# The last four output chunks of each feed-forward taken in two token parts, in a hybrid decoder step

## The chip, the cores and the metric

One Trainium2 chip, one of its cores. The metric is the device time of one execution, in microseconds (us). The kernel before was run three times: 1607.17, 1608.97 and 1611.85 us, median 1608.97. One further execution was recorded by the profiler; all rows below are from it.

## What is computed

The reference is one inference step of a decoder of two layers, for a prompt of 512 tokens and a sample group of 8 sequences with 4 new tokens each. Layer 0 has retention and a spatial-gating MLP, layer 1 native sparse attention; after each comes a gated feed-forward with a causal depthwise convolution. Every sub-layer stands between two RMS norms, and the normed output is added to the residual:

```python
def rms_norm(x, g):
    xf = x.astype(jnp.float32)
    y = xf * lax.rsqrt(jnp.mean(xf * xf, -1, keepdims=True) + EPS)
    return y.astype(x.dtype) * g
# at the end of a feed-forward, with o its output:
#   x = x + rms_norm(o, g_ffn_post)        then, in layer 0, the mixer of layer 1 takes
#   h = rms_norm(x, g_mix_pre)
# and in layer 1, x is the output (y_prompt, y_sample)
```

D_MODEL is 1024, D_FF 2816. A norm needs the mean of squares over all 1024 features of a token, so over all output chunks of the feed-forward, but of no other token.

## The kernel before

Activations are held with features on the 128 partitions and T = 544 tokens as columns (32 sample tokens, then 512 of the prompt), as DC = 8 chunks of 128 features: `xT` is the residual stream, `y` the output of a sub-layer. A product in float32 is made of three in a faster type: each operand is split in a high and a low part (`hH`, `hL` for the normed input, `aH`, `aL` for the gated activations, `wH`, `wL` for a unit of weights). ScalarE makes the high part of a unit (`split_hi`), VectorE the low one (`split_lo`), and a unit's low part releases its products on TensorE. Weights come unit by unit through two slots of `raw`, loaded by SP's queue in the order of `unit_plan`.

A feed-forward runs in two halves of the hidden features, each with 11 units in (up-projection, convolution, GELU, gate) and 8 units out, one for each output chunk m of 128 features. In the second half VectorE adds the chunk to `y` (L2285), ScalarE squares it into a scratch tile, and TensorE sums the squares over features in four column groups at once (L844, L1205: `mean_d` gives the mean). A product over a chunk is 11 x 3 x 2 matmuls, the last 2 being the two halves of 272 tokens (L714 written straight for chunks 0 and 1, L1150 in a hardware loop for chunks 2 to 7).

End of layer 0: `expanded_norms` (TensorE from L844 and L851, VectorE L1951 to L1983) gets the second norm without waiting for the residual: it sums x squared, x times gy and gy squared beside the chunks, in `ffn`, and makes both roots from them. Then VectorE scales `y` (L1969), adds to `xT` (L1975; three of eight chunks on GpSimd, L2563), scales for the next norm (L1983) and subtracts to get `hL` (L1909), chunk by chunk; ScalarE copies `hH`. The next work is the first input projection of layer 1, token units O_IN and O_IN + 1 (two halves of the features of the same 512 output columns): 8 k-chunks x 4 token tiles x 3 matmuls of 512 columns (L725), with `sample_products` (L761) for the 32 sample tokens. Each such pair is followed by the next one, whose low split stands on VectorE behind two memsets (L2344, L2345) and the sample rows (L2157, L2160).

End of layer 1: square sum, root (ScalarE), reciprocal (VectorE, L1904), `spread_rstd` (TensorE copies the factor to all partitions, L879), `residual(7)` (L1995, L1999), then per chunk five transposes on TensorE (L683), copies to `yout` on ScalarE, and stores by SP (L673, L674) after chunks 4, 7 and 8. `stay_busy` (L888) issues filler matmuls.

Each engine runs its own list in program order; semaphores tie them together.

## Time and profile before

| | |
|---|---|
| median of three runs | 1608.97 us (1607.17 to 1611.85) |
| profiled execution, span | 1612.0 us |
| TensorE busy | 1567.7 us, 97% |
| VectorE busy | 836.5 us, 52% |
| ScalarE busy | 690.7 us, 43% |
| GpSimd busy | 229.9 us, 14% |
| last product of layer 0's feed-forward to first token product | 717.8 to 732.3 us |
| last product of layer 1's feed-forward to the end | 1590.6 to 1612.0 us |

Times in rows are us from the span's start. The span is that of one execution, 3.0 us above the median of the runs. Busy time of TensorE counts pipelined matmuls that overlap each other, so the pace of products is read from the distance of their starts or from the chain's pieces, not from the duration of one. PE is TensorE's matmuls, PEld its weight loads, DVE VectorE, ACT ScalarE, POOL GpSimd, SP the queue of SyncE.

### The profile page before, as it was taken

How to read it: one execution, taken by the hardware profiler on the slowest of the kernel's cores; microseconds unless marked ns; L12 is line 12 of the kernel's file. 1: busy time of each engine (PE TensorE's matmuls, PEld its weight loads, DVE VectorE, ACT ScalarE, POOL GpSimd, SP SyncE). 2: the span in 40 equal slices, each digit the busy share in tenths (PEclk: the TensorE clock that was granted, in tenths of full speed). 3: DMA queues.
4: the chain of work that ended last, by engine and by line, in shares of the span. 5: the costliest groups of instructions: out<-in, count | busy, mean ns of one | idle time of the engine just before them, and what ended most of it. 6: DMA issues, size and time to landing. Idle time of an engine off the chain costs nothing.

```text
span 1612.0 us, 29956 instructions
## 1 busy us (share of the span) xinstructions
PE 1567.7 (97%) x12323; PEld 1401.0 (87%) x12323; DVE 836.5 (52%) x1359; ACT 690.7 (43%) x1311; POOL 229.9 (14%) x574
## 2 busy tenths in 40 slices
PE   8999999999999999998999999999989999999998
PEld 7799989699999999996677566667989999999997
DVE  4855452655532555568234676743585552355523
ACT  5222134555532545432323565655545552355522
POOL 3000001300000000002013444422020000000001
PEclk9999999999999999999999899999999999999999
DMA  7322337023233332322344400033203324233231
GB/s 229 101 81 81 100 80 188 17 83 101 62 95 96 86 97 62 95 70 80 114 132 92 150 9 2 1 119 78 79 27 92 90 60 116 79 96 87 63 86 56
DMA packets 180274, 138.38 MB, mean 86 GB/s; under 512 B 11408, under 2 KB 164272, under 8 KB 180112
## 3 DMA queue, kind: packets, MB, share of 16 engines
q1 hardware_dynamic: 172288, 113.26, 24.4%
q0 software_dynamic: 7888, 23.79, 5.1%
q8 instruction: 64, 1.05, 0.3%
q14 instruction: 34, 0.28, 0.1%
HBM read 128.21 MB, written 13.01 MB: 88 GB/s over the span
## 4 chain that ended last, share of the span: by engine, by line
PE 89%; DVE 6%; ACT 2%; issue 1%; POOL 1%; DMA 0%; POOLq 0%; ACTq 0%; DVEq 0%
PE gemm L1150 42%; PE gemm L714 18%; PE gemm L725 9%; PE misc L683 6%; PE gemm L1290 3%; PE misc L1321 2%; PE misc L888 1%; DVE hL L1909 1%; PE misc L1426 1%; PE gemm L888 1%; PE misc L761 1%; DVE y L1983 1%; DVE y L1969 1%; PE misc L844 1%; PE misc L1315 0%
## 5 line engine op out<-in xcount | busy, mean ns | idle before, releaser
L1898 DVE TENSOR_TENSOR wL<-raw,wH 128x2048 fp32r<-128x2048 f32 (+1 forms) x106 | 219.6, 2072 | 151.0 <-ACT wH L1460 150.8
L1150 PE MATMUL gemm<-hH,wH 128*128 128x272 f32 x1280 | 268.5, 291 | 0.2
L1150 PE MATMUL gemm<-hH,wL 128*128 128x272 f32 x1280 | 264.8, 288 | 0.0
L1150 PE MATMUL gemm<-hL,wH 128*128 128x272 f32 x1280 | 264.0, 288 | 0.0
L1460 ACT ACTIVATE wH<-raw 128x2048 fp32r<-128x2048 f32 (+2 forms) x110 | 185.9, 1690 | 74.0 <-PE gemm L725 37.5
L1150 PEld LDWEIGHTS gemm<-hH,wH 128*128 128x128 f32 x1280 | 200.6, 188 | 6.1 <-issue 4.1
L1150 PEld LDWEIGHTS gemm<-hL,wH 128*128 128x128 f32 x1280 | 201.1, 188 | 0.0
L1150 PEld LDWEIGHTS gemm<-hH,wL 128*128 128x128 f32 x1280 | 199.9, 189 | 0.0
L2262 DVE SCALAR_TENSOR_TENSOR conv<-up,rows_t,conv 128x560 f32<-128x560 f32 x88 | 70.6, 802 | 208.2 <-ACT conv L1460 208.2
L1460 ACT ACTIVATE up<-gemm 128x32 f32<-128x32 f32 (+2 forms) x264 | 66.0, 324 | 175.0 <-PE gemm L1150 153.7
L714 PE MATMUL gemm<-hH,wH 128*128 128x272 f32 (+1 forms) x624 | 132.6, 294 | 0.9 <-issue 0.6
L714 PE MATMUL gemm<-hL,wH 128*128 128x272 f32 (+1 forms) x624 | 129.3, 289 | 0.0
L714 PE MATMUL gemm<-hH,wL 128*128 128x272 f32 (+1 forms) x624 | 129.2, 288 | 0.0
L1150 PE MATMUL gemm<-aH,wH 128*128 128x272 f32 x528 | 110.3, 290 | 0.0
L1150 PE MATMUL gemm<-aL,wH 128*128 128x272 f32 x528 | 109.0, 288 | 0.0
L1150 PE MATMUL gemm<-aH,wL 128*128 128x272 f32 x528 | 109.0, 287 | 0.0
L714 PEld LDWEIGHTS gemm<-hH,wH 128*128 128x128 f32 (+1 forms) x624 | 97.6, 188 | 6.2 <-issue 4.8
L2605 POOL COPY tail<-up 128x2 f32<-128x2 f32 x88 | 16.4, 187 | 605.2 <-ACT up L1460 605.2
L725 PE MATMUL gemm<-wH,hH 128*128 128x512 f32 x224 | 92.0, 411 | 6.7 <-DVE hL L1909 4.1
L714 PEld LDWEIGHTS gemm<-hL,wH 128*128 128x128 f32 (+1 forms) x624 | 98.1, 188 | 0.1
L714 PEld LDWEIGHTS gemm<-hH,wL 128*128 128x128 f32 (+1 forms) x624 | 97.3, 188 | 0.1
L725 PE MATMUL gemm<-wH,hL 128*128 128x512 f32 x224 | 89.3, 399 | 0.0
(416 smaller groups left out, 2725.5 us busy)
## 6 DMA issues: line engine op xcount, KB each, us to landing
raw<-in_f_w_in SPq DMA_DIRECT2D x88, 512.0 KB, 4.9
raw<-in_f_w_out SPq DMA_DIRECT2D x32, 704.0 KB, 4.6
raw<-in_e_w_in SPq DMA_DIRECT2D x12, 1024.0 KB, 5.1
raw<-in_o_w_in SPq DMA_DIRECT2D x10, 1024.0 KB, 5.1
raw<-in_e_w_out SPq DMA_DIRECT2D x4, 1024.0 KB, 6.1
raw<-in_o_w_out SPq DMA_DIRECT2D x16, 256.0 KB, 6.7
pages<-in_cache_cmp POOLq DMA_DIRECT2D x10, 256.0 KB, 4.1
xin<-in_x_prompt SPq DMA_DIRECT2D x4, 512.0 KB, 6.5
```

Source lines behind the costliest of these rows:

```text
L683: ins = pe.transpose(out, in_, ident[base:base + k, base:base + k])
L714: ins = pe.matmul(gemm[c % 2][0:m, n, 0:TH], w, x[:, k, n * TH:(n + 1) * TH], start=(n_k == 0 and part == 0), stop=(n_k == nk - 1 and part ...
L725: ins = pe.matmul(token_bank(u, t), x, w, start=(k == 0 and part == 0), stop=(k == DC - 1 and part == 2))
L761: ins = pe.matmul(b4[32 * q:32 * q + 32, :], xs[:, 4 * part + q, :], raw[:, u % 2, q * 512:(q + 1) * 512], start=(part == 0), stop=(part = ...
L888: pe.matmul((b7 if bank is None else bank)[:, 0:P], ident[:, :], ident[:, :], start=True, stop=True)
L1150: ins = pe.matmul(gemm[odd][:, n, 0:TH], w, x[:, k, n * TH:(n + 1) * TH], start=(k == 0 and part == 0), stop=(k == nk - 1 and part == 2))
L1290: ins = pe.matmul(slot[:, g2, 0:keys], qTs[j][half, r, rows], (ksT, kwT)[br][half, j, 0:keys], start=True, stop=True)
L1321: ins = pe.matmul(misc[64 * g2:64 * g2 + 64, 2 + grp % 2, r * P:(r + 1) * P], kvN[:, 1 + kt, (2 * br + 3) * 256 + g * HD:(2 * br + 3) * 25 ...
L1460: order(act.activation(out, in_, func, **kw), sem_)
L1898: order(dve.tensor_tensor(unit_view(wL, u), unit_view(raw, u), unit_view(wH, u).bitcast(F32), ALU.subtract), lo_ready)
L2262: order(dve.scalar_tensor_tensor(conv[:, j, :], U[:, j, 1:1 + CW], w[:, 17:18], conv[:, j, :], ALU.mult, ALU.add))
L2605: order(pool.tensor_copy(tail[:, e % 2, 32 * j:32 * j + 2], U[:, j, UW - 2:UW]))
```

## The change

The 544 tokens are split in two parts: part 0 has the 32 sample tokens and the first 256 of the prompt (288 columns), part 1 the other 256. In the second half of each feed-forward output chunks 0 to 3 are made whole as before, all written straight; chunks 4 to 7 are made for part 0 first and then for part 1, so their four weight units are held to the end (two in the slots, two in new tiles that lie on buffers which the feed-forward has finished with). Squares of all chunks are kept (`squares`, in the place of `hL`), and each part's are summed at once by `sum_part`. The expanded norms of layer 0 are dropped: the second norm of each part takes squares of the updated `xT`. The sums, spreads, residuals and fills of part 0 stand between products of part 1; in layer 0 those of part 1 stand between the token products of part 0 (`first_tokens` replaces the first two token units). VectorE does all the adds to `xT`; GpSimd's are dropped at the ends of both feed-forwards. In layer 1 the turns of part 0 stand between the products of chunk 7, and the stores are made per part. The diff, cut to what is run at these places:

```diff
+WHOLE = 4
+PARTS = ((0, 288, 72), (288, 256, 64))
...
-                units.append(("ffn_out", layer, (half, m), 1))
+                units.append(("ffn_out", layer, (half, m), 2 if half and m >= WHOLE else 1))
...
+            y_rows = o["y_prompt"][0].rearrange("(t p) d -> p t d", p=P)
+            for m0, m1 in ((0, 4), (4, 8)):
+                sp.wait_ge(out_ev, m1)
+                cols = slice(m0 * P, m1 * P)
+                sp.dma_start(y_rows[:, 0:2, cols], yout[0][:, 1:3, cols]).then_inc(out_stored, 16)
+                sp.dma_start(o["y_sample"].rearrange("b s d -> (b s) d")[:, cols], yout[0][0:NS, 0, cols]).then_inc(out_stored, 16)
             for m0, m1 in ((0, 4), (4, 7), (7, 8)):
-                sp.wait_ge(out_ev, 2 * m1)
+                sp.wait_ge(out_ev, DC + m1)
                 cols = slice(m0 * P, m1 * P)
-                sp.dma_start(o["y_prompt"][0].rearrange("(t p) d -> p t d", p=P)[:, :, cols], yout[:, 1:NT, cols]).then_inc(out_stored, 16)
-                sp.dma_start(o["y_sample"].rearrange("b s d -> (b s) d")[:, cols], yout[0:NS, 0, cols]).then_inc(out_stored, 16)
-            sp.wait_ge(out_stored, 16 + 96)
+                sp.dma_start(y_rows[:, 2:4, cols], yout[1][:, :, cols]).then_inc(out_stored, 16)
+            sp.wait_ge(out_stored, 16 + 16 * 7)
...
+            def sum_part(i, p):
+                first, _, w = PARTS[p]
+                pe.wait_ge(part_squared, RH + i + 1)
+                for m in range(DC):
+                    for q in range(4):
+                        at = first + q * w
+                        ins = pe.matmul(part_sums(p)[32 * q:32 * q + 32, :], mean_d[:, :], squares[:, m, at:at + w], start=(m == 0), stop=(m == DC - 1))
+                order(ins, part_summed)
+            def spread_part(i, p):
+                w = PARTS[p][2]
+                pe.wait_ge(part_rec, RH + i + 1)
+                for q in range(4):
+                    ins = pe.matmul(part_scale(p)[:, q * w:(q + 1) * w], spread[:, q, :], rr[:, 0:w], start=True, stop=True)
+                order(ins, part_spread)
...
+            def late_product(layer, m, p, k0=0, k1=FH):
+                u, c = (F0 if layer == 0 else F1) + 2 * FH + DC + m, late_chunk(layer, m, p)
+                if k0 == 0:
+                    if p == 0:
+                        unit(u)
+                    take_slot(c)
+                wh, wl = unit_view(wH, u), unit_view(wL, u)
+                for k in range(k0, k1):
+                    cols = slice(k * P, k * P + P)
+                    for part, (w, x) in enumerate(((wh, aH), (wh, aL), (wl, aH))):
+                        ins = pe.matmul(gemm[c % 2][:, p, 0:PARTS[p][1]], w[:, cols], x[:, k, part_of(p)],
+                                        start=(k == 0 and part == 0), stop=(k == FH - 1 and part == 2))
+                if k1 == FH:
+                    order(ins, gemm_done)
+            def first_tokens():
+                u = O_IN
+                unit(u)
+                for k in range(DC):
+                    if k == 4:
+                        sample_products(u, xsO)
+                        u = O_IN + 1
+                        unit(u)
+                    pe.wait_ge(h_ready, DC * 3 + k + 1)
+                    for t in range(1, 3):
+                        ins = token_products(u, k, t)
+                        if k == DC - 1:
+                            order(ins, gemm_done)
+                    if k in (1, 6):
+                        sum_part(2 if k == 1 else 3, 1)
+                    elif k in (3, 7):
+                        spread_part(2 if k == 3 else 3, 1)
+                sample_products(u, xsO)
+                for c in (FIRST_CHUNK[O_IN], FIRST_CHUNK[O_IN] + 1):
+                    take_slot(c)
+                for k in range(DC):
+                    u = O_IN + k // 4
+                    pe.wait_ge(h_ready, DC * 4 + k + 1)
+                    for t in range(3, NT):
+                        ins = token_products(u, k, t)
+                        if k == DC - 1:
+                            order(ins, gemm_done)
+                    if k == 3:
+                        order(ins, part_done)
...
+            def turn_out(p, m):
+                n = p * DC + m
+                pe.wait_ge(part_x, RH + DC * (2 + p) + (m + 1 if p else DC))
+                if n >= 2:
+                    pe.wait_ge(out_ev, n - 1)
+                at = 0
+                for t in ((0, 1, 2), (3, 4))[p]:
+                    w = NS if t == 0 else P
+                    ins = turn(misc[0:w, m % 2, at:at + P], xT[:, m, tile_start(t):tile_start(t) + w])
+                    at += P
+                order(ins, out_turned)
...
+                for m in range(WHOLE, DC):
+                    late_product(layer, m, 0)
+                late_product(layer, 4, 1, 0, 4)
+                sum_part(4 * layer, 0)
+                late_product(layer, 4, 1, 4)
+                spread_part(4 * layer, 0)
+                late_product(layer, 5, 1)
                 if layer == 0:
-                    expanded_norms(n, FIRST_CHUNK[O_IN] - 1, sqf)
+                    late_product(layer, 6, 1, 0, 4)
+                    sum_part(1, 0)
+                    late_product(layer, 6, 1, 4)
+                    spread_part(1, 0)
+                    late_product(layer, 7, 1)
                     return
-                square_sum(n, DC - 1, sqf)
-                stay_busy(6)
-                spread_rstd(n)
+                late_product(layer, 6, 1)
+                for k in range(0, FH, 4):
+                    turn_out(0, k // 2)
+                    turn_out(0, k // 2 + 1)
+                    late_product(layer, 7, 1, k, min(k + 4, FH))
+                turn_out(0, 6)
+                turn_out(0, 7)
+                sum_part(5, 1)
+                stay_busy(8, gemm[0][:, 0, :])
+                spread_part(5, 1)
+                stay_busy(6, gemm[0][:, 0, :])
+                for m in range(DC):
+                    turn_out(1, m)
+                    if m < DC - 2:
+                        stay_busy(2, gemm[0][:, 0, :])
...
+            def part_root(i, p):
+                act.wait_ge(part_summed, RH + i + 1)
+                if i:
+                    act.wait_ge(part_rec, RH + i)
+                activate(rq[:, 0:PARTS[p][2]], part_sums(p), ACT.Sqrt, part_rooted, bias=eps[:, 0:1])
+            def part_square(m, p):
+                activate(squares[:, m, part_of(p)], y[:, m, part_of(p)], ACT.Square, part_squared if m == DC - 1 else None)
+            def part_square_x(s, p):
+                for m in range(DC):
+                    act.wait_ge(part_x, RH + DC * s + m + 1)
+                    activate(squares[:, m, part_of(p)], xT[:, m, part_of(p)], ACT.Square, part_squared if m == DC - 1 else None)
+            def part_fill(fill, p):
+                for k in range(DC):
+                    act.wait_ge(ht_ready, DC * (fill - 2) + k + 1)
+                    activate(hH[:, k, part_of(p)], y[:, k, part_of(p)], ACT.Copy, h_hi)
...
+                for m in range(WHOLE, DC):
+                    if m < DC - 1:
+                        split_hi(first + 2 * FH + DC + m + 1)
+                    late_square(m, 0)
+                part_root(4 * layer, 0)
+                late_square(4, 1)
                 if layer == 0:
-                    expanded_roots(n)
+                    part_square_x(0, 0)
+                    late_square(5, 1)
+                    split_hi(O_IN)
+                    part_root(1, 0)
+                    late_square(6, 1)
+                    part_fill(3, 0)
+                    late_square(7, 1)
+                    split_hi(O_IN + 1)
+                    part_root(2, 1)
+                    part_square_x(1, 1)
+                    part_root(3, 1)
+                    part_fill(4, 1)
+                    return
+                late_square(5, 1)
+                late_square(6, 1)
+                for m in range(6):
+                    take_out(0, m)
+                late_square(7, 1)
+                take_out(0, 6)
+                take_out(0, 7)
+                part_root(5, 1)
+                for m in range(DC):
+                    take_out(1, m)
...
+            def part_reciprocal(i, p):
+                w = PARTS[p][2]
+                dve.wait_ge(part_rooted, ROOTED_AFTER + i + 1)
+                if i:
+                    dve.wait_ge(part_spread, RH + i)
+                order(dve.reciprocal(rr[:, 0:w], rq[:, 0:w]), part_rec)
+            def part_residual(i, s, p, gain):
+                dve.wait_ge(part_spread, RH + i + 1)
+                for k in range(DC + 1):
+                    if k < DC:
+                        order(dve.scalar_tensor_tensor(y[:, k, part_of(p)], y[:, k, part_of(p)], gains[:, k, gain:gain + 1],
+                                                       part_scale(p), ALU.mult, ALU.mult), part_y)
+                    if k:
+                        dve.wait_ge(part_y, RH + DC * s + k)
+                        order(dve.tensor_tensor(xT[:, k - 1, part_of(p)], xT[:, k - 1, part_of(p)], y[:, k - 1, part_of(p)], ALU.add), part_x)
+            def part_fill(i, s, fill, p, gain):
+                dve.wait_ge(part_spread, RH + i + 1)
+                dve.wait_ge(part_x, RH + DC * (s + 1))
+                for k in range(DC + 1):
+                    if k < DC:
+                        order(dve.scalar_tensor_tensor(y[:, k, part_of(p)], xT[:, k, part_of(p)], gains[:, k, gain:gain + 1],
+                                                       part_scale(p), ALU.mult, ALU.mult), ht_ready)
+                    if k:
+                        dve.wait_ge(h_hi, DC * fill + k)
+                        order(dve.tensor_tensor(hL[:, k - 1, part_of(p)], y[:, k - 1, part_of(p)], hH[:, k - 1, part_of(p)].bitcast(F32), ALU.subtract), h_ready)
+                    if p == 0 and k in (4, 8):
+                        order(dve.tensor_copy(xsO[:, k - 4:k, :], y[:, k - 4:k, 0:NS]), xs_ready)
...
+                def late_sum(m, p):
+                    c = late_chunk(layer, m, p)
+                    dve.wait_ge(gemm_done, c + 1)
+                    order(dve.tensor_tensor(y[:, m, part_of(p)], y[:, m, part_of(p)], gemm[c % 2][:, p, 0:PARTS[p][1]], ALU.add), evacuated[c % 2])
+                for m in range(WHOLE, DC):
+                    if m < DC - 1:
+                        split_lo(first + 2 * FH + DC + m + 1)
+                    late_sum(m, 0)
+                post, pre = (NORM_GAIN[3], NORM_GAIN[4]) if layer == 0 else (NORM_GAIN[7], None)
+                part_reciprocal(4 * layer, 0)
+                late_sum(4, 1)
+                part_residual(4 * layer, 2 * layer, 0, post)
+                late_sum(5, 1)
+                if layer == 0:
+                    part_reciprocal(1, 0)
+                    split_lo(O_IN)
+                late_sum(6, 1)
+                if layer == 0:
+                    part_fill(1, 0, 3, 0, pre)
+                late_sum(7, 1)
+                if layer == 0:
+                    split_lo(O_IN + 1)
+                part_reciprocal(2 if layer == 0 else 5, 1)
+                part_residual(2 if layer == 0 else 5, 2 * layer + 1, 1, post)
+                if layer == 0:
+                    part_reciprocal(3, 1)
+                    part_fill(3, 1, 4, 1, pre)
```

## Rows read from the trace of the kernel before

**Rows 1.** The page: shares of the chain that ended last, by engine.
```profile
PE 89%; DVE 6%; ACT 2%; issue 1%; POOL 1%; DMA 0%; POOLq 0%; ACTq 0%; DVEq 0%
```
**Rows 2.** The chain around layer 0's last chunks: start us, us, what.
```profile
682.28 0.37 PE misc L1205 x8
682.65 8.50 PE gemm L1150 x66
...
718.13 0.48 PE misc L851 x16
```
**Rows 3.** TensorE's timeline: start us, us, what, count, [idle before].
```profile
732.26 0.47 PE L725 MATMUL gemm<-wH,hH 128*128 128x512 f32 x1 [4.12 <-DVE hL L1909]
...
748.67 1.07 PE L761 MATMUL misc<-raw,xsO 128*32 128x512 f32 x8 [2.15 <-DVE xsO L1988]
...
762.17 0.40 PE L725 MATMUL gemm<-wH,hL 128*128 128x512 f32 x1
762.40 0.40 PE L725 MATMUL gemm<-wH,hH 128*128 128x512 f32 x1
```
**Rows 4.** Stretches: from:to, length, busy of five engines, granted clock, DMA share, GB/s.
```profile
732.20:736.10 3.90, 3.84 (x10) 3.05 (x11) 3.90 (x4) 0.37 (x1) 0.00 (x0) 0.56 0.02 4
746.50:753.20 6.70, 4.55 (x18) 2.97 (x18) 5.86 (x9) 2.57 (x2) 4.32 (x6) 0.75 0.59 185
...
918.00:928.00 10.00, 8.05 (x76) 5.21 (x76) 7.19 (x24) 4.55 (x16) 4.38 (x8) 1.00 0.33 106
```
**Rows 5.** The chain through layer 1's last chunks to the last copy.
```profile
1520.89 8.25 PE gemm L714 x66
...
1582.09 8.47 PE gemm L1150 x66
...
1594.11 1.18 PE misc L879 x8
...
1605.50 0.69 PE misc L683 x5
...
1607.35 0.49 ACT yout L1460
```
**Rows 6.** VectorE's timeline at the end of layer 0.
```profile
720.33 1.00 DVE L1951 RECIPROCAL rr<-rq 128x136 f32<-128x136 f32 x1 [0.99 <-ACT rq L1460]
...
749.02 1.34 DVE L2344 MEMSET kvN<- 128x1536 f32 x1 [0.49 <-issue]
...
754.23 2.27 DVE L1898 TENSOR_TENSOR wL<-raw,wH 128x2048 fp32r<-128x2048 f32 x1
763.40 0.33 DVE L2373 TENSOR_TENSOR rt<-kvN,cosO 128x160 f32<-128x160 f32 x1 [6.90 <-ACT kvN L1460]
763.64 0.32 DVE L2373 TENSOR_TENSOR rt<-kvN,sinO 128x160 f32<-128x160 f32 x1
```
**Rows 7.** ScalarE's timeline beside layer 0's last chunks.
```profile
700.80 0.66 ACT L1460 ACTIVATE conv<-y 128x544 f32<-128x544 f32 x1 [5.75 <-DVE y L2285]
...
702.01 1.37 ACT L1460 ACTIVATE wH<-raw 128x1408 fp32r<-128x1408 f32 x1
```
**Rows 8.** TensorE's timeline in the attention of layer 1: an idle of 1.87 us.
```profile
920.64 0.66 PE L683 MATMUL misc<-ident_sb,pr 128*128 128x128 f32 x4 [1.87 <-POOL pr L2677]
```
**Rows 9.** The page: loads of the output weights, KB each, us to landing.
```profile
raw<-in_f_w_out SPq DMA_DIRECT2D x32, 704.0 KB, 4.6
```
**Rows 10.** The last two stores: line, KB, us from issue to landing.
```profile
out_y_prompt<-yout SPq DMA_DIRECT2D x1, 256.0 KB, 3.6
...
out_y_sample<-yout SPq DMA_DIRECT2D x1, 16.0 KB, 2.9
```
**Rows 11.** VectorE's timeline in the last residual of layer 1.
```profile
1595.33 1.47 DVE L1995 SCALAR_TENSOR_TENSOR y<-y,gains,misc 128x544 f32<-128x544 f32 x2 [1.29 <-PE misc L879]
1596.72 0.72 DVE L1999 TENSOR_TENSOR xT<-xT,y 128x544 f32<-128x544 f32 x1
1597.36 1.46 DVE L1995 SCALAR_TENSOR_TENSOR y<-y,gains,misc 128x544 f32<-128x544 f32 x2
```

## What the change is predicted to do

> **What bounds the kernel now.** I read the page's chain of work that ended last, then that chain in order of time, then the timelines of the two places that the change touches. TensorE's work is 89% of the chain [rows 1], so time can come out only where it idles, runs filler or is slowed, at the ends of the two feed-forwards. End of layer 0: a whole output chunk (66 products of 272 columns) takes 8.50 us, a square sum 0.37 [rows 2]. After the last chunk the chain runs through norms on VectorE. TensorE idles 4.12 us before the first token product and 2.15 before the second sample product [rows 3], each time followed by half clock (0.56 and 0.75 granted over the stretches) [rows 4]. End of layer 1: from the last product to the end of the span lie 21.4 us of sums, spreads, filler and turns [rows 5]. I count from the start of output chunk 4 of the second half, called 0. In layer 0 that is 682.65 [rows 2], and the first product of the third token unit starts at 762.40 [rows 3]: 79.75 us. In layer 1 it is 1582.09 less three chunks with their sums (8.47 + 0.37 each), 1555.6, which is 56.4 us before the end of the span [rows 2, 5].
>
> **Ahead of 0.** Three square sums leave each layer: 3 x 0.37 = 1.1 us each [rows 2]. Chunks 2 to 7 of the second half also leave TensorE's loop. Chunks 0 and 1, written straight, take 8.25 us, those in the loop 8.47 to 8.50 [rows 2, 5]: 0.25 a chunk, so 0.5 for chunks 2 and 3. Together 1.6 a layer. The expanded sums leave VectorE and ScalarE in layer 0; both waited for TensorE there [rows 6, 7], worth nothing.
>
> **Prices of narrower instructions.** Product: 8.25/66 = 125 ns at 272 columns, 227 at 512 [rows 3], 0.43 ns a column. A first-part chunk (33 of 288) is 4.35 us, a second-part one (33 of 256) 3.90. VectorE steps, start to start: 0.64 (add) and 0.69 (scale) at 544 columns [rows 11], 0.24 at 160 [rows 6]; between them 0.37 and 0.42 at 288, 0.34 and 0.39 at 256. ScalarE: 0.66 at 544 columns, 0.49 at 384 [rows 5, 7]; so 0.42 and 0.40. Reciprocal: 1.00 at 136 columns [rows 6], no other width shown, so 0.5 (by columns) to 1.0; I take 0.55. Square sums: 16 instructions of 136 columns in 0.48 us, 30 ns each, less than the 57 their columns alone would stream [rows 2]. The sum of a part is 8 x 4 matmuls in two passes, 64 instructions of 72 or 64 columns. Bounds 1.0 us (by columns) and 2.9 (46 ns each, as in the 0.37 rows); I take 30 ns, 1.92 us, the nearest row, in which the groups overlap and not the columns seem to set the pace. The Trainium skill (TensorE: Matmul & The Clock Gate, section "Wait — 56ns, not 53.3ns?") speaks against this change here: start to start never falls below about 25 ns, however few the columns. By that floor a sum could not fall below 1.6 us, and the total would be some 1 us lower; no row here has so few columns. Spread: 8 instructions of 136 columns in 1.18 [rows 5]; 1.05 here.
>
> **Layer 0, step by step.** The weights of chunk 5 are split 4.42 after 0 (add 0.72, square 0.66, wH 1.37 [rows 7, 11], wL 2.27 x 1408/2048, or 1.6 [rows 6]), needed at 4.35: 0.1 lost. Those of 6 and 7 have 0.4 to 0.5 in hand, and the load of chunk 7, issued at 4.4 and landing in 4.6 [rows 9], 0.6; cover that, if gone, costs its lateness, at most 1. First parts end 17.55. 12 products, sum to 20.9, 21 products, spread to 24.4, chunk 5 to 28.3, 12 of chunk 6 to 29.7. VectorE runs the residual of part one from 24.45, 8 x (0.42+0.37), to 30.75; the last square ends 31.2. **TensorE waits 1.5 us**, sums to 33.55, ends chunk 6 at 36.0. ScalarE has the token unit's hi split (1.91) ahead of the root, VectorE reciprocal and lo split (2.27) ahead of the fill: 33.5, 33.95, 34.5, 36.8. Fill from 37.2 at 0.88 a chunk (scale, 0.09 waiting for ScalarE's copy, subtract) and sample copies: 44.9. Queued behind it is the last add of part two, though its chunk ended at 41.0. TensorE does two k of tokens 1 and 2 (6 x 0.227 each) to 43.9 and **waits for squares to 45.7**, 1.8. Sum to 48.0, two k to 50.75, spread 51.8; the second token unit's lo split and the reciprocal end beside it. Residual to 57.7, squares 58.15; TensorE, after sample products and three k, **waits 1.4**. Sum 60.5, last k, spread 62.9, fill of part two: first chunk ready 64.3, then 48 token products (10.9) to 75.4. VectorE ends that fill at 69.95. Behind it stand the drain (0.5), two memsets and the sample rows (5.2 from 749.02 to 754.23), and only then the lo split of the third token unit (2.27) [rows 6]: 77.85. Before, that split ended at 756.5, six us ahead of its use; now **TensorE waits 2.45**. 78.0 against 79.75: 1.75 gained, 3.35 with what lies ahead of 0.
>
> So the stall of 4.12 is not removed but cut in pieces: two residuals, two fills and two splits form one chain with the sums, and what is late next is VectorE. POOL no longer adds three of the eight chunks, so VectorE makes 16 half adds where it made 5 whole. POOL's loads behind the barrier start some 4 us later, 4 us ahead of the ropes that need them: covered. TensorE's drain at the barrier falls into the wait of 1.8.
>
> **The clock.** Idle of 4.12 and 2.15 us was followed by half clock, idle of 1.87 at 920 was not: the clock is at full there [rows 3, 4, 8]. A stretch costs its missing clock: 0.44 x 3.90 and 0.25 x 6.70, both 1.7 us [rows 4]. Before has two of them inside its 79.75; after has waits of 1.5, 1.8, 1.4 and 2.45. Bounds: none, 0, and four, 6.8. I take one, for the wait of 2.45, nearest to the 2.15. Layer 0 nets 3.35 - 1.7 = 1.65.
>
> **Layer 1.** As in layer 0 to 28.3; chunk 6 to 32.2, residual of part one done 30.75. Six of its eight turns (0.41 a chunk, by 5 in 0.68 [rows 5]) stand inside chunk 7: 38.6. Two more turns to 39.4, squares 39.5, sum 41.5; root and reciprocal are done 42.3, but 16 filler matmuls hold the spread to 44.15. Residual of part two 5.85, to 50.05; last turn and take 51.05. One store, not two: 2.9 to 3.6 to landing [rows 10] and 0.4: 54.4 to 55.1 against 56.4, I take 1.65 gained, 3.25 with 1.6. The cover pays little: sum, spread and turns put into the products (5.5 us) give back most of what the tail loses.
>
> **Sum.** 1.65 + 3.25 = 4.9 us of the profiled 1612.0, taken off the median of 1608.97: 1604.0, rounded.
>
> **Rivals.** (A) The cover holds in full: VectorE keeps up, and layer 0 is TensorE's work alone: products 33.0, 4 sums 7.7, 4 spreads 3.4, samples 2.0, 96 token products 21.8, so 67.9, a gain of 11.85 + 1.6; with layer 1, 1592.3. For: the products need no norm. Against: the steps of the chain above are VectorE's own [rows 6]. Chance 0.1. (B) No half clock in layer 0, and sums near their low bound: 3.35 + 3.25 = 6.6, and up to 2.8 more (3 x 0.92): 1599.6 to 1602.4; I take 1601. For: 1.87 us without a drop. Against: 30 ns is what the rows have for the same instruction. Chance 0.22. (C) Half width does not bring half the time on VectorE. Residuals and fills put 64 of its steps on layer 0's chain and 16 on layer 1's, most waiting for another engine or for the step before. At 0.06 us a step above the interpolated values the 4.9 are gone; at 0.12 it is 1613.6, slower than before. For: no row has 256 or 288 columns, and a new wait stands at each step of the fills. Against: in before's last residual the same alternation runs without gaps (1.46 for two scales, 0.71 for the add after them) [rows 11]. Chance 0.1. Forecast: 0.58.
>
> **How the numbers follow.** Forecast 1604.0, own range 1601.5 to 1608. Sums (1.0 to 2.9, three on layer 0's chain), reciprocals (0.45 each) and further stretches (1.7 each) move it; more of this lies above than below. Range for 8 in 10: 1598 to 1609.5, which leaves out A and most of C. What a measurement can tell from no change is about 0.3%, 4.8 us. Below 1604.15: A, most of B (0.2) and 0.2 of the forecast, 0.50. Above 1613.8: the worse part of C, 0.08. Within: 0.42.
>
> **What would show it.** Idle of TensorE before the second, third and fourth sum of layer 0, 1.4 to 1.8 us each, ended by ScalarE's squares; 2.4 before the third token unit, ended by wL; 64 sum instructions in 1.9 us; VectorE nearly without gaps from 24 to 78 after 0; 15 us from the last product to the end in layer 1. Wrong if the third unit's wL is ready ahead of TensorE, if a sum takes about 1 us, if half-width steps differ by over 0.05 us from 0.42/0.37, or if more than one stretch at half clock stands in layer 0.

## The result, and the profile after

The changed kernel takes 1599.15 us (median of four runs, 1595.89 to 1600.99) against 1608.91 for the kernel before beside it: ratio 0.9918, interval 0.9898 to 0.9938. That is 9.8 us faster, where 4.9 were forecast. The profiled execution has a span of 1594.2 us (1612.0 before).

First the two places, measured as in the prediction: a place is the stretch from the start of output chunk 4 (called 0) to the first product of the third token unit in layer 0, and to the end of the span in layer 1. Below is the chain in order of time at the end of layer 0 (start us, us, what); the origin 0 is 678.86.

```profile
654.10 24.76 PE gemm L750 x198
678.86 4.40 PE gemm L933 x33
...
698.15 1.14 PE misc L911 x64
699.29 2.68 PE gemm L933 x21
701.97 0.86 PE misc L919 x8
...
704.15 0.42 DVE y L2093
704.58 0.37 DVE xT L2097
...
708.95 0.81 ACT squares L1574 x3
709.76 0.21 issue
709.97 1.90 ACT wH L1574
...
712.12 0.60 DVE rr L2086
712.72 1.09 DVE wL L2067
...
718.60 0.37 DVE hL L2109
718.97 0.14 DVE xsO L2111
...
722.22 0.34 DVE y L2485
```

Compare with [rows 2, 6]. The chain went through TensorE's products and one fill on VectorE. From 702.85 on it now goes back and forth between VectorE and the engines that it waits for: residual of part one (steps of 0.42 and 0.37), squares and a split on ScalarE, a split and a fill on VectorE, the late add at 722.22, and the same again for part two with its sums and spreads. VectorE is busy for 39.5 of the 50.2 us from 702.83 to 753.07. A sum of a part (L911) is 1.14 us long, a spread (L919) 0.86. The first line is three whole chunks with no square sum between: 8.25 us each.

TensorE's timeline, the instructions that it idled before (start, us, what, [idle before and what ended it]):

```profile
709.81 1.21 PE L911 MATMUL misc<-squares,mean_d 128*32 128x72 f32 x64 [1.65 <-ACT squares L1574]
...
723.05 1.10 PE L911 MATMUL misc<-squares,mean_d 128*32 128x64 f32 x64 [1.24 <-ACT squares L1574]
727.64 1.10 PE L919 MATMUL misc<-rr,spread_sb 128*128 128x64 f32 x8 [0.55 <-DVE rr L2086]
...
735.20 1.10 PE L911 MATMUL misc<-squares,mean_d 128*32 128x64 f32 x64 [1.11 <-ACT squares L1574]
740.29 0.47 PE L761 MATMUL gemm<-wH,hH 128*128 128x512 f32 x1 [0.58 <-DVE hL L2109]
```

These answer to the 4.12 and 2.15 us of [rows 3]. The first product of the third token unit starts at 753.11, after an idle of 1.5 ended by `wL` (waits by releaser: us in total, times, longest):

```profile
PE gemm L761 <- DVE wL L2067: 1.5, 1, 1.5
```

So the place is 74.25 us, against 79.75 before. Its stretches (from:to, length, busy of five engines, granted clock, DMA share, GB/s) are all at the full clock, unlike [rows 4]:

```profile
678.86:709.80 30.94, 29.27 (x282) 28.60 (x281) 15.21 (x27) 10.50 (x19) 0.00 (x0) 1.00 0.30 94
709.80:727.60 17.80, 15.79 (x214) 13.70 (x214) 12.96 (x24) 8.66 (x15) 0.00 (x0) 1.00 0.00 1
727.60:753.11 25.51, 22.26 (x168) 16.58 (x168) 19.74 (x41) 11.85 (x23) 4.45 (x6) 1.00 0.46 125
```

The chain at the end of layer 1, from its chunk 4:

```profile
1541.88 4.40 PE gemm L933 x33
...
1573.65 0.66 PE misc L719 x6
1574.31 1.40 PE gemm L933 x12
...
1580.48 1.10 PE misc L911 x64
1581.58 1.98 PE gemm L982 x16
1583.56 0.84 PE misc L919 x8
...
1590.54 0.72 ACT yout L1574 x2
```

1541.88 to the end at 1594.2 is 52.3 us, against 56.4. The gains of the profile are thus 5.5 us in layer 0, 4.1 in layer 1, and what three fewer square sums bring ahead of each place: from the start of chunk 0 to that of chunk 4 it takes 33.1 us (from 645.73 and from 1508.74) where it took 34.7 (from 647.95 and from 1520.89), so 1.6 a layer, 12.7 in all. The spans differ by more (17.8). Their mean granted clock was 0.996 and 0.990, which is 6 and 16 us lost to half clock, most of that difference outside the places.

### The profile page after: what moved, and what is told of

Read it like the earlier page. It is cut to its first block, busy times and chain, and to the rows that moved or that the text cites. A ratio compares the mean times of both kernels' runs of the same rounds, so it can differ in the third digit from the quotient of the medians.

```text
span 1594.2 us, 30277 instructions
## 1 busy us (share of the span) xinstructions
PE 1550.8 (97%) x12493; PEld 1392.5 (87%) x12493; DVE 823.4 (52%) x1392; ACT 690.0 (43%) x1329; POOL 217.9 (14%) x568
## 4 chain that ended last, share of the span: by engine, by line
PE 88%; DVE 6%; ACT 2%; issue 2%; POOL 1%; DMA 1%; POOLq 1%; ACTq 0%; DVEq 0%
PE gemm L1244 37%; PE gemm L750 20%; PE gemm L761 8%; PE misc L719 6%; PE gemm L933 3%; PE gemm L1418 2%; PE misc L1449 2%; PE misc L982 1%; PE gemm L982 1%; PE misc L1554 1%; PE misc L797 1%; DVE hL L2078 1%; PE misc L1443 1%; PE misc L1092 0%; ACT wH L1574 0%
## 5 line engine op out<-in xcount | busy, mean ns | idle before, releaser
L2067 DVE TENSOR_TENSOR wL<-raw,wH 128x2048 fp32r<-128x2048 f32 (+1 forms) x102 | 213.1, 2089 | 152.9 <-ACT wH L1574 152.8
L1574 ACT ACTIVATE wH<-raw 128x2048 fp32r<-128x2048 f32 (+2 forms) x106 | 180.5, 1703 | 77.9 <-PE gemm L761 40.4
L2458 DVE SCALAR_TENSOR_TENSOR conv<-up,rows_t,conv 128x560 f32<-128x560 f32 x88 | 70.6, 802 | 207.9 <-ACT conv L1574 207.9
L2820 POOL COPY tail<-up 128x2 f32<-128x2 f32 x88 | 16.2, 184 | 605.2 <-ACT up L1574 605.2
L761 PE MATMUL gemm<-wL,hH 128*128 128x512 f32 x224 | 87.9, 392 | 0.0
L2891 POOL TENSOR_SCALAR pr<-pr,rscale,gN 128x128 f32<-128x128 f32 (+3 forms) x128 | 76.5, 608 | 72.7 <-DVE rscale L2619 72.5
L1574 ACT ACTIVATE y<-gemm 128x544 f32<-128x544 f32 x32 | 20.0, 625 | 144.8 <-PE gemm L1244 75.3
```

The lines of the kernel that those rows point to most:

```text
L761: ins = pe.matmul(token_bank(u, t), x, w, start=(k == 0 and part == 0), stop=(k == DC - 1 and part == 2))
L1574: order(act.activation(out, in_, func, **kw), sem_)
L2067: order(dve.tensor_tensor(unit_view(wL, u), unit_view(raw, u), unit_view(wH, u).bitcast(F32), ALU.subtract), lo_ready)
L2458: order(dve.scalar_tensor_tensor(conv[:, j, :], U[:, j, 1:1 + CW], w[:, 17:18], conv[:, j, :], ALU.mult, ALU.add))
L2891: order(pool.tensor_scalar(part, part, rscale[:, n % 4, g2:g2 + 1], gN[:, qt + 1, at:at + 1], ALU.mult, ALU.mult), scaled)
```

## Experiments

**The same kernel again.** The changed kernel was run twice more, unedited, each time on another chip.

> The changed kernel again, for one chip with the others. Theory: 13 us under before (ratio 0.992), of which layer 0's place (from output chunk 4 to the first product of the third token unit) has 74.3 us against 79.75, layer 1's (from chunk 4 to the end) 52.3 against 56.4, and 1.6 lie ahead of each. Rival: the gain is mostly a chance of the clock in the profiled executions; then the ratio would be nearer 0.996 and the two lengths would differ from those by several us.

1601.17 us against 1613.10, ratio 0.9933 (0.991 to 0.9956); places 74.25 and 52.3 us.

> The changed kernel beside the filled one, on the same chip. Theory: layer 0's place 74.25 us and layer 1's 52.3 again, since no wait in them depends on a transfer; the time 3.5 to 4.5 us above the filled kernel. Rival (what the two later edits bring lies within the spread of the half-clock stretches elsewhere): the difference is under 1.5 us.

1600.49 against 1612.05, ratio 0.9931 (0.9916 to 0.9946); places 74.23 and 52.3; 2.9 us above the filled kernel (below), less than the theory's 3.5 to 4.5 and more than the rival's 1.5. The places of the changed kernel repeat to 0.05 us from chip to chip while single executions of one kernel spread over 5 us and more, so edits are best judged by the places. Those of the kernel before repeat less well (see layer 1 alone, below).

**Is the 0.25 us a chunk the loop's?** The kernel before, with the loop over chunks 2 to 7 of the second half written out:

```diff
+                    if half:
+                        for m in range(2, DC):
+                            unit(u1 + m)
+                            feature_chunk(u1 + m, 0, FH, aH, aL)
+                            square_sum(n, m - 1, sqf)
+                        break
```

> The kernel before with output chunks 2 to 7 of each second half written straight and not in TensorE's hardware loop; nothing else. Theory: a chunk falls from 8.50 to 8.25 us, 12 chunks, 3.0 us faster (ratio 0.998). Rival: the 0.25 us belong to something that the chunks in the loop meet anyway (waits for the split, the queue of weight loads), and the time stays as before.

1611.98 against 1613.10, ratio 0.9993 (0.998 to 1.0007): no difference that the times can show, though the theory's 0.998 is at the edge. The chain decides:

```profile
654.74 8.25 PE gemm L714 x66
663.00 0.37 PE misc L844 x8
663.37 8.45 PE gemm L714 x66
...
689.83 8.50 PE gemm L714 x66
```

The chunk with no sum ahead takes 8.25, the straight chunks behind a sum 8.45 to 8.50. The 0.2 follows the square sum and not the loop; in the changed kernel, where no sum stands between them, chunks 2 and 3 take 8.25 too. A sum costs 0.37 + 0.2 = 0.57 us. Ahead of 0 stand three sums, but only chunks 2 and 3 behind a sum: 1.1 + 0.4 to 0.5, the 1.6 of the rows. The prediction had the total right and put its 0.5 down to the wrong cause.

**Layer 1 alone.** Layer 0 as before, layer 1 as changed:

```diff
-                units.append(("ffn_out", layer, (half, m), 2 if half and m >= WHOLE else 1))
+                units.append(("ffn_out", layer, (half, m), 2 if layer and half and m >= WHOLE else 1))
```

> The kernel before in layer 0, the changed one at the end of layer 1 alone (two parts, straight chunks, stores in two parts). Theory: 4.1 us at the place and 1.6 ahead of it, 5.7 us under before (ratio 0.9965), with layer 0's place as before, 79.75 us and with its two stretches at half clock. Rival: the end is no better cut in two, as I priced it (1.65 at the place): 3.3 us (0.998).

1607.99 against 1613.10, ratio 0.9964 (0.9949 to 0.9979): 5.8 us by the ratio (3.4 to 8.2), and 4.1 in the place with 1.6 ahead of it make 5.7. (In the profiled execution one load of weights took 6.14 us instead of 4.6 and its products began 0.6 late; its place was 52.9.) So layer 1 gives 5.7 of the 12.7 us, and it was forecast at 3.25. Layer 0 was not run alone.

The expectation was wrong on layer 0, which is here as before. Its place is 78.05 us (681.49 to 759.54), not 79.75. The idle of 2.15 us before the second sample product is there, but the clock stays at full behind it (granted 1.00 from 747.3 to 753.6; 0.75 in [rows 4]). The other two profiles with this layer 0 and no filler, the straight kernel and the one without GpSimd's adds, have the half-clock stretch and 79.6. So 1.7 us of the 79.75, and of the 5.5 gained, come and go with the execution: where the stretch stays away, the change gains 3.8 in layer 0.

**Does a square sum of a part lie on the chain?** Each sum is made twice over, 128 instructions in place of 64; the second pass starts afresh, so nothing else changes:

```diff
-                for m in range(DC):
+                for m in [*range(DC), *range(DC)]:
```

> The changed kernel with each square sum of a part made twice, the second writing over the first (128 matmul instructions in place of 64). Theory: a sum costs 1.1 us; in layer 0 the first and the fourth stand fully on the chain, the second and the third hide 1.0 and 0.7 of it behind ScalarE's split: 2.7 us there, 2.2 in layer 1, so 5 us over the changed kernel. At the price on record, 1.92, it would be 3.8 to 4.6 us in layer 0 and 3.8 in layer 1, some 8 over it.

1605.71 us, ratio 0.9952 (0.9938 to 0.9967), 4.5 above the changed kernel on the same chip, where the theory said 5 and the recorded price some 8. Layer 0's four sums grow by 1.0, 1.0, 0.9 and 0.9 us, its place by 2.45, to 76.7; layer 1's two grow by 1.0 and 1.3 (the second has a break of 0.14 in it), its place by 2.3, to 54.6. TensorE's timeline in layer 0:

```profile
723.89 1.99 PE L911 MATMUL misc<-squares,mean_d 128*32 128x64 f32 x128 [0.83 <-ACT squares L1574]
...
736.11 1.99 PE L911 MATMUL misc<-squares,mean_d 128*32 128x64 f32 x128 [1.08 <-ACT squares L1574]
742.11 0.47 PE L761 MATMUL gemm<-wH,hH 128*128 128x512 f32 x1 [0.58 <-DVE hL L2109]
```

Two thirds of the growth reach the end of the place. The rest is taken up in two spots. Behind the second sum it is 0.6: the fill stood behind VectorE's low split there, and now it waits for the spread. At the third it is 0.8: the idle of 0.55 before its spread (for a reciprocal queued behind the split of `wL`) is gone. The other waits stay, the last one (1.50, for `wL`) too. So a sum is on the chain, and the forecast, which had each at 1.92, lost much as this kernel does.

**What sets the pace of such sums?** The changed kernel with streams of matmuls of other widths behind its end (added work only):

```diff
+                for w in (16, 32, 48, 64, 72, 100, 136, 200, 256):
+                    for m in range(DC):
+                        for q in range(4):
+                            pe.matmul(gemm[1][32 * q:32 * q + 32, 0, 0:w], mean_d[:, :], squares[:, m, 2 * q:2 * q + w], start=True, stop=True)
```

> The changed kernel with streams of filler after its last transpose: 32 matmuls with 32-column weights in four column groups at 16, 32, 48, 64, 72, 100, 136, 200 and 256 columns; 8 with 128-column weights at the same; 11 of the faster type at 64 to 512. They lengthen the end and change no output. On record a sum instruction was priced at 30 ns whatever the columns. Theory now: its time follows the columns above a floor of about 16 ns: 16 at 64, 17 at 72, 22 at 100, 30 at 136, 43 at 200. Rival: the floor is the weight load, and 30 ns at 136 is for another reason; then one value below 136 and a step.

Groups by form (line, engine, operation, names, shapes, count | busy us, mean ns of one | idle before). Busy time runs from the first start to the last end, so the distance of starts is (busy less the mean of one) over 63. The stream at 136 columns is broken by an idle of 0.4, so there it is (busy less two means) over 62:

```profile
L1345 PE MATMUL gemm<-squares,mean_d 128*32 128x256 f32 x64 | 3.8, 378 | 0.0
...
L1348 PE MATMUL gemm<-squares,ident_sb 128*128 128x256 f32 x16 | 3.6, 379 | 0.0
...
L1345 PE MATMUL gemm<-squares,mean_d 128*32 128x200 f32 x64 | 3.0, 332 | 0.0
L1345 PE MATMUL gemm<-squares,mean_d 128*32 128x136 f32 x64 | 2.3, 280 | 0.4 <-issue 0.4
...
L1345 PE MATMUL gemm<-squares,mean_d 128*32 128x100 f32 x64 | 1.6, 248 | 0.0
...
L1345 PE MATMUL gemm<-squares,mean_d 128*32 128x64 f32 x64 | 1.1, 218 | 0.0
...
L1345 PE MATMUL gemm<-squares,mean_d 128*32 128x32 f32 x64 | 0.7, 197 | 0.0
```

That is (3.8 - 0.38)/63 = 54 ns at 256 columns, 42 at 200, 28 at 136, 21 at 100, 14 at 64 and 8 at 32. The pace goes by the columns, 0.21 to 0.22 ns each down to 64 and 0.25 at 32. The floor of 16 ns that the theory expected is not there; at 16 columns it is 8 ns again. So the value lies near the low bound of the prediction (1.0 us, by columns), and the step that the columns don't set the pace was wrong.

The run also shows how far the four groups overlap. L1348 is the same float32 matmul with weights 128 columns wide in place of 32: (3.6 - 0.38)/15 = 215 ns at 256 columns, four times the 54. (Against the 0.43 ns a column of a product, which is in the faster type, the sums' 0.21 look like a gain of two only.) The floor that the Trainium skill states (TensorE: Matmul & The Clock Gate, section "Wait — 56ns, not 53.3ns?"), about 25 ns from start to start however few the columns, would give 1.6 us a sum; the 14 ns at 64 columns and 8 at 32 lie below it, so it does not hold for these sums in four column groups.

**The token unit's split, earlier.** The lo split of the third token unit is put ahead of the sample rows on VectorE:

```diff
+                if n == 1:
+                    split_lo(u + 1)
...
-                if 0 < n < 10:
+                if 1 < n < 10:
```

> The changed kernel with the low split of the third token unit ahead of the sample rows in VectorE's queue, one move. Theory: TensorE's wait of 1.5 us ahead of the third token unit goes, layer 0's place 72.8 us in place of 74.3. Rival: something else releases that unit (the high split, which waits for the unit before it), and the place stays at 74.

The place is 72.6 us (678.98 to 751.56; theory 72.8): the idle of 1.5 us before the third unit is gone (72 products in one piece from 740.42 on). The queue behind which that split stood was worth 1.65 us.

**The late add, earlier.** VectorE's last add of part two goes into the fill of part one, its square likewise, root and reciprocal ahead of the second token unit's split:

```diff
+                    if i == 1 and k == 4:
+                        late_sum(7, 1)
...
-                    part_fill(1, 0, 3, 0, pre)
-                late_sum(7, 1)
+                    part_fill(1, 0, 3, 0, pre, late_sum)
+                else:
+                    late_sum(7, 1)
+                part_reciprocal(2 if layer == 0 else 5, 1)
```

> The changed kernel with VectorE's last add of part two moved from behind the fill of part one into it (after its fourth chunk), with ScalarE's square and the root and reciprocal that follow it ahead of the split of the second token unit. Theory (VectorE's own order, a queue behind the fill, makes the idle of 1.24 us before the third sum and lays the reciprocal and lo split in series): that idle goes, the second sum of part two is made some 3 us earlier, and layer 0's place is 72.5 us instead of 74.25. Rival (the chain behind it is bound by VectorE's total work, which is unchanged, so what is gained is waited out before the third token unit): the idle before the third token unit grows to about 3 us, and the place stays at 74.25, or grows by 1.7 if that idle is followed by half clock.

The place is 72.6 us (681.39 to 754.01) where the theory said 72.5 and the rival 74.25. TensorE's timeline:

```profile
736.10 1.10 PE L911 MATMUL misc<-squares,mean_d 128*32 128x64 f32 x64 [1.64 <-ACT squares L1574]
...
741.19 0.47 PE L761 MATMUL gemm<-wH,hH 128*128 128x512 f32 x1 [0.58 <-DVE hL L2112]
754.01 0.50 PE L761 MATMUL gemm<-wH,hH 128*128 128x512 f32 x1 [1.51 <-DVE wL L2068]
```

There is no idle before the third sum any more; the one before the fourth grew from 1.11 to 1.64, and the one before the third unit stayed at 1.5. VectorE's total work did not grow; its order was worth 1.6 us. Counted from 0, the third sum starts 1.4 us earlier (42.8 against 44.2) and the fourth 1.6 (54.7 against 56.3; the theory had 3). The edit moves both the add and the root with its reciprocal. The 1.4 at the third sum, ahead of the reciprocal, is the add's; what each would bring alone at the end of the place no run tells.

**Both, and less filler in layer 1.** The reordered kernel has both edits, the fourth sum behind all token products of the second unit, and four filler matmuls in the place of eight after layer 1's last sum:

```diff
-                    if k in (1, 6):
+                    if k in (1, 7):
...
+                spread_part(3, 1)
...
-                stay_busy(8, gemm[0][:, 0, :])
+                stay_busy(4, gemm[0][:, 0, :])
```

> The changed kernel with five moves and no other work: (1) VectorE's last add of part two stands inside the fill of part one (ahead of its fifth chunk), ScalarE's square of it likewise; (2) root and reciprocal of part two ahead of the splits of the second token unit; (3) the fourth sum after the eighth k of the token products, the sample products between it and its spread; (4) the low split of the third token unit ahead of the sample rows; (5) 8 filler matmuls fewer ahead of the last spread. Theory: layer 0's place is one chain through VectorE and its queue, so it falls from 74.3 to 70, layer 1's from 52.3 to 51.4: 5 us under the changed kernel, 0.989 against before. Rival: the place is bound by TensorE's own work by now, with waits that only move; then 1 us or less.

1598.21 against 1611.67, ratio 0.9921 (0.9907 to 0.9934). Layer 1's place is 51.6 (theory 51.4), layer 0's 72.4 in place of 70. The timeline and the stretch behind it:

```profile
739.28 0.60 PE L761 MATMUL gemm<-wH,hH 128*128 128x512 f32 x1 [1.57 <-DVE hL L2113]
```

```profile
739.20:751.90 12.70, 12.62 (x48) 10.22 (x49) 10.10 (x18) 5.79 (x10) 4.46 (x6) 0.87 0.53 139
```

0.13 x 12.7 = 1.65 us lost to half clock. To see whether that idle is its cause, the filled kernel puts filler into it:

```diff
                 spread_part(3, 1)
+                stay_busy(6)
```

> The reordered kernel with one more edit: the spread of the last sum of layer 0 is issued right behind the second unit's last products, and six filler matmuls stand behind it, where TensorE idled 1.57 us and a stretch at half clock followed. Theory (the idle causes the half-clock stretch): no half clock between the second and third token unit, layer 0's place (start of output chunk 4 to the first product of the third token unit) 70.6 us, against 72.3 in the reordered kernel and 74.25 in the changed one; layer 1's place 51.4 to 51.6; the time about 1.7 us below the reordered kernel's. Rival (the stretch comes from the sparse work before the idle, or from the barrier, and not from the idle itself): the stretch stays, and the place is 72.3 or a little longer.

1597.62 against 1612.05, ratio 0.9903 (0.9887 to 0.992), the fastest of all. The place is 70.7 us (681.03 to 751.70), theory 70.6, and the stretch runs at full clock:

```profile
740.55 0.47 PE L761 MATMUL gemm<-wH,hH 128*128 128x512 f32 x1 [0.18 <-DVE hL L2114]
```

```profile
740.55:751.80 11.25, 11.25 (x49) 9.21 (x50) 10.22 (x18) 5.98 (x10) 4.46 (x6) 1.00 0.46 127
```

In this profile, with TensorE busy there, the drop did not come. (The spread stands where it stood in the reordered kernel; the filler is the only edit.) It is one profile against one, though, and idles that are the same in every profile (2.15 above, 2.26 below) were followed by half clock in some and not in others, so that the filler did it is likely and not shown. Nor is a busy TensorE enough: in the kernel with other widths the granted clock fell to 0.50 (1621.4 to 1629.4) in the middle of the full-width float32 stream, with no idle since its start at 1615.4. That the filled kernel beats the changed kernel rests on the places (3.5 and 0.7 us) and on the medians on one chip (1597.62, 1600.49); the intervals of the two ratios still overlap (to 0.992, from 0.9916).

**What was the clock's part of the gain?** The kernel before with filler in the idles at the end of layer 0:

```diff
+                if u == O_IN + 1:
+                    stay_busy(7)
...
-                stay_busy(10, idle)
+                stay_busy(10 if n == 5 else 26, idle)
```

> The kernel before with filler matmuls in the two idle times of TensorE at the end of layer 0 (16 more counts after the last spread, 3.6 us; 7 ahead of the second sample products, 1.6 us). Theory: the two stretches at half clock at 732 and 749 go, and nothing else changes: 3.4 us under before (0.998), layer 0's place 76.3 us in place of 79.7. So 3.4 of the 5.5 us that the change gains there are the clock's. Rival: half clock comes from what the engine does over a longer time, not from the idle just ahead, or the filler is late itself; the place stays near 79.7.

1612.26 against 1611.67, ratio 1.0002 (0.9989 to 1.0015). Both half-clock stretches of [rows 4] are gone:

```profile
718.00:735.00 17.00, 15.35 (x134) 13.95 (x123) 15.75 (x21) 5.07 (x7) 3.50 (x2) 1.00 0.00 1
735.00:760.00 25.00, 24.37 (x118) 18.16 (x118) 18.88 (x27) 7.97 (x11) 6.24 (x7) 1.00 0.47 128
```

Yet the place is only 1.65 us shorter (78.1), not 3.4. The last sample product of the second unit starts 65.8 after 0, 66.0 before: up to there VectorE's fill sets the pace, and TensorE's first slow stretch was hidden behind it. Of layer 0's 5.5 us the clock is therefore 1.65, the chain 3.85, and the profile of layer 1 alone, in which the second stretch did not come, says the same (78.05). And the time of the whole kernel did not follow even that. In its profile a later stretch went slow: the 24 products behind an idle of 2.26 us for which the profile shows no releaser ("issue"), and which every kernel has:

```profile
785.37 2.26 issue
787.63 7.36 PE gemm L725 x24
```

In the kernel before these take 5.78 us at full clock. The same idle of 2.25 to 2.26 stands in all 14 profiles here; in four of them the slow form (7.2 to 7.4 us) followed, in two of kernels whose layer 0 is as before and in two whose layer 0 is as changed. What decides it stays open.

**GpSimd's adds.** The kernel before with all adds to `xT` on VectorE:

```diff
-        POOLED = (1, 3, 5)
+        POOLED = ()
```

> The kernel before, with all eight adds to the residual stream on VectorE where three were on GpSimd. Theory: three more adds of 0.64 us each (1.9) are paid back by VectorE's steps no longer being slowed beside GpSimd, so the first input of layer 1 is ready within 0.5 us of before's and layer 0's place is 79.3 to 80.3 us; dropping GpSimd's adds is then no part of what the change costs. Rival (GpSimd's adds were worth their full time): the place is 81.6 us, 1.9 longer than before's, and the change pays about that at each of its ends.

Both kernels' timelines of VectorE, before and then without GpSimd's adds:

```profile
726.45 1.86 DVE L1969 SCALAR_TENSOR_TENSOR y<-y,gains,up 128x544 f32<-128x544 f32 x1
```

```profile
726.07 0.78 DVE L1969 SCALAR_TENSOR_TENSOR y<-y,gains,up 128x544 f32<-128x544 f32 x1
726.77 0.72 DVE L1975 TENSOR_TENSOR xT<-xT,y 128x544 f32<-128x544 f32 x1
```

The place is 79.6 us against 79.75: three more adds of 0.64 cost nothing, since three of VectorE's steps were longer beside GpSimd's adds: the scale took 1.86 us instead of 0.78, and two subtractions (730.95 and 738.28 in the kernel before) took 1.16 and 1.19 instead of 0.72. That is 2.0 us given back for the 1.9 added. Layer 1's end is as long as before, too (29.9 us from the start of chunk 7). As a cause of the change's cost or gain, dropping them is out.

## Why the prediction was right in kind and half in size

**What held.** The path was the forecast one: no whole cover (rival A), the stall cut in pieces, VectorE late next. The half-width steps were 0.42, 0.37, 0.39 and 0.34 to the hundredth, so rival C falls. Each wait stood where it was foretold, ended by the foretold engine, three of them by ScalarE's squares and the last by `wL`: 1.65, 1.24, 1.11 and 1.5 us for 1.5, 1.8, 1.4 and 2.45. Layer 1 took 14.7 us from its last product (1579.5) to the end. The 15 given as a sign fits, but by luck: the prediction's own terms, 38.6 to 54.75, make it 16.2. VectorE was not nearly without gaps (above).

**What failed.** The change gained twice what was forecast, and the time came out below the prediction's own range. The step that failed is the price of a part's square sum, taken as 64 instructions at 30 ns, 1.92 us, with the columns held not to set the pace. The runs showed 1.10 to 1.21 us, at a pace that goes by the columns. The prediction had named "a sum takes about 1 us" as a sign of being wrong. Two smaller terms failed beside it: the fills were too dear, and a half-clock stretch was laid where none came. By the rows the gain was 12.7 us, 7.8 more than forecast; sums and spreads are 4.4 of these, half clock 1.7, the fills 1.35, the stores 0.75 (below).

**Where it left the forecast,** in us after 0, layer 0:

| | forecast | measured |
|---|---|---|
| first spread done | 24.4 | 24.0 |
| fill of part one starts | 37.2 | 36.2 |
| that fill ends | 44.9 | 43.4 |
| third sum starts | 45.7 | 44.2 |
| third spread done | 51.8 | 49.9 |
| fourth sum starts | 58.15 | 56.3 |
| first chunk of part two ready | 64.3 | 61.3 |
| third unit starts | 78.0, and 1.7 for clock | 74.25 |

- **The price of a sum**: 1.92 us taken, 1.10 to 1.21 in the rows. In layer 0 the four sums are 3.1 us too dear. The schedule also gives three of them 0.4 more than that price (31.2 to 33.55, 45.7 to 48.0, 58.15 to 60.5) with no term that says why, and no row shows it. Clock apart, the place is 3.75 us shorter than forecast (78.0 against 74.25). The fills are 1.35 of that, so 2.4 of what the sums and spreads (0.85 in place of 1.05) were too dear came through; the rest was taken up where another engine's queue was late next, behind ScalarE's high split of a token unit (709.97) at the second sum and behind VectorE's low split at the third. The two sums of layer 1 are 1.6. The bounds held the value, the choice between them was wrong: I read the 30 ns of the 0.48 us row as a pace of instructions, though 136 columns at 0.22 ns give it as well. Streams of other widths tell these apart; no row of before did.
- **The fills** came out at 7.1 us where 7.7 were summed and at 6.3 where 7.05 were. The wait for ScalarE's copy, charged at 0.09 a chunk, is mostly absent: scale and subtract follow each other at 0.42 and 0.37.
- **Half clock** was forecast once (1.7 us) and came not at all in the place. The idle it was pinned to was 1.5 instead of 2.45. The sums have no part in that, since both TensorE's products and VectorE's queue start from the same spread there, and with every sum doubled the idle is still 1.50. It is the second fill, 0.75 shorter, and the products, 0.2 longer. The count could not have been told by the length of idle alone: 1.57 us was followed by half clock in the reordered kernel, and 1.65 in none of the nine profiles that have it.
- **Layer 1**: 54.75 forecast, 52.3 measured. 1.6 are the two sums, 0.5 the turns between products (0.33 us in place of 0.41), 0.75 the stores (2.9 us from the last copy's end to the end of the span); 0.4 the two spreads; against that, the part products ahead of the first sum took 0.3 longer than priced and the filler 0.4.
- **Ahead of 0**: 1.6 forecast and 1.6 by the rows, a third of it for a reason that was wrong (above).

**The sum by rows and the time.** Places and what lies ahead give 5.5 + 4.1 + 3.1 = 12.7 us, or 11.0 where the kernel before is spared its second half-clock stretch; the three comparisons gave 9.8, 11.9 and 11.6. Taking the time lost to half clock as span times (1 less the granted clock), averaged over the executions beside the second comparison, before lost 17.5 us and the change 14.4; beside the third, 16.1 and 14.1. By the places alone it should be 3.4 less, so 0.3 to 1.4 of the clock's gain is given back in later stretches such as the one at 784 (7.23 us for 24 products in one profile of the changed kernel). This account is rough: the kernel with double sums lost only 10.4 us to half clock, 4 less than the changed kernel beside it, and still took 4.5 us more, where its places say 4.75. That what is left of the difference (up to 3 us in the first comparison) is spread from execution to execution is argued, not shown.

Rival B had both its conditions met. It gave 1601 for sums near their low bound and no half clock, which is nearer than the forecast and got a chance of 0.22. One of the two, the absence of half clock, was luck as far as the runs tell: idles as long were followed by it in some profiles.

## What to carry to other kernels

When a stall is cut up by tiling, write the schedule of the engine that is late next in its queue order: here two misplacements in VectorE's queue (a 0.34 us add with the reciprocal behind it, a 2.27 us split) cost 1.6 us each, where the change had gained 5.5. Where one row fits both a price by instructions and one by columns, don't choose between them by nearness; carry both through the schedule, waits and clock included. Where a place can hold a half-clock stretch, profile more than one execution before counting its gain: 1.7 of the 5.5 us here came and went. Filler that ends such a stretch pays only where TensorE, and not the engine it waits for, sets the pace.

## What the runs showed of the hardware

- Float32 matmuls with 32-column weights in four column groups overlap four-fold: 54 ns from start to start at 256 columns, against 215 with 128-column weights; 14 at 64, 8 at 32 and at 16.
- A square sum between the products of a chunk costs 0.2 us beyond its own 0.37, in the products behind it.
- Half clock followed an idle of 1.57 us in one profile, an idle of 2.26 in 4 profiles of 14, and one of 2.1 in two of three; it did not follow 1.65 in any of nine. It also came with no idle, in the middle of a stream of full-width float32 matmuls of few columns (granted 0.50).
- TensorE can idle with no engine to wait for ("issue"): 2.26 us after the turns at about 780 in each kernel, 2.3 and 1.8 between streams of narrow matmuls in the kernel with other widths. The cause is not shown.
- A VectorE scale of 544 columns took 1.86 us beside GpSimd's add, 0.78 without it; a subtraction 1.16 and 1.19, 0.72 without.
